# Gate matrices of a PEER layer: the one-hot rows that move, unweighted and contiguous, the weight in the stationary rows

### What is the reference?

```python
def peer_ffn(h, w_q, sub_k1, sub_k2, expert_u, expert_v):
    ...
    top_s, pos = lax.top_k(cand_s, PEER_TOPK)             # 16 of 256 candidates, for each of 8 heads
    idx = jnp.take_along_axis(cand_i, pos, axis=-1)       # expert = i1 * 128 + i2
    gates = jax.nn.softmax(top_s, axis=-1).astype(h.dtype)
    ...
    def expert_block(args):
        xb, eb, wb = args
        act = jax.nn.gelu(jnp.einsum('td,ted->te', xb, expert_u[eb]), approximate=False) * wb
        return jnp.einsum('te,ted->td', act, expert_v[eb])
```

### What was edited?

The weight moves to the stationary one-hot (i2). The moving one-hot (i1) is no longer multiplied, is laid out with each token's 128 values side by side, and is made by VectorE from `iotab` and the indices, both broadcast. The order on VectorE becomes: one-hot of i2, its product with the weight, one-hot of i1. Stationary reads keep their step of 8 elements. Sums, buffers and semaphores stay.

```diff
@@ gates
                         tl = (gi % 2) * 4 + tt
-                        oa = ohA[o % 3][:].rearrange("p (i t) -> p i t", t=OB)
                         ob = ohB[o % 3][:].rearrange("p (i t) -> p i t", t=OB)
-                        mm = e.matmul(bk(6 + gi % 2)[:, tt * 128:(tt + 1) * 128], lhsT=ob[:, :, tl], rhs=oa[:, :, tl], start=True, stop=True)
+                        mm = e.matmul(bk(6 + gi % 2)[:, tt * 128:(tt + 1) * 128], lhsT=ob[:, :, tl], rhs=ohA[o % 3][:, tl * 128:(tl + 1) * 128], start=True, stop=True)
@@ one_hots
-                        oa = ohA[og % 3][:].rearrange("p (i t) -> p i t", t=OB)
                         ob = ohB[og % 3][:].rearrange("p (i t) -> p i t", t=OB)
                         io = iorep[:].rearrange("p (i t) -> p i t", t=OB)
                         if part == 0:
                             ...
-                            me.step(e.tensor_tensor(out=oa, in0=io, in1=I1T[:, tk:tk + OB].unsqueeze(1).to_broadcast([128, 128, OB]), op=ALU.is_equal))
-                            mark["oa"] = me.n
+                            me.step(e.tensor_tensor(out=ob, in0=io, in1=I2T[:, tk:tk + OB].unsqueeze(1).to_broadcast([128, 128, OB]), op=ALU.is_equal))
+                            mark["ob"] = me.n
                         elif part == 1:
-                            e.wait_ge(s_dve, mark["oa"])
-                            e.tensor_tensor(out=oa, in0=oa, in1=WT[:, tk:tk + OB].unsqueeze(1).to_broadcast([128, 128, OB]), op=ALU.mult)
+                            e.wait_ge(s_dve, mark["ob"])
+                            e.tensor_tensor(out=ob, in0=ob, in1=WT[:, tk:tk + OB].unsqueeze(1).to_broadcast([128, 128, OB]), op=ALU.mult)
                         else:
-                            e.tensor_tensor(out=ob, in0=io, in1=I2T[:, tk:tk + OB].unsqueeze(1).to_broadcast([128, 128, OB]), op=ALU.is_equal).then_inc(v_oh, 1)
+                            e.tensor_tensor(out=ohA[og % 3][:].rearrange("p (t i) -> p t i", t=OB), in0=iotab[:].unsqueeze(1).to_broadcast([128, OB, 128]),
+                                            in1=I1T[:, tk:tk + OB].unsqueeze(2).to_broadcast([128, OB, 128]), op=ALU.is_equal).then_inc(v_oh, 1)
```

### Where does the old version spend its time?

The page is one execution under the profiler, slowest core; times in us unless marked ns, Lnnn a source line. Parts: engine busy times, 40 slices in busy tenths (PEclk is TensorE's granted clock), DMA queues, the critical chain, the costliest instruction groups (busy, mean ns, idle before and its releaser), DMA issues.

```text
span 3574.4 us, 63348 instructions; the slowest of 8 cores (3538.0 to 3574.4 us)
## 1 busy us (share of the span) xinstructions
PE 2980.5 (83%) x18388; PEld 1920.8 (54%) x18388; DVE 1861.1 (52%) x6701; ACT 1144.9 (32%) x2414; POOL 374.6 (10%) x476
## 2 busy tenths in 40 slices
PE   4886587632316789999999999999999999999998
PEld 2654243212202456666666666666666666666665
DVE  5753344320045676566566666665666656643211
ACT  3652364310002333333333332332333333333211
POOL 1343144431110000000000000000000000000000
PEclk9998698866667979999999999999999999999987
DMA  8993774579995437778877877887887887887886
GB/s 255 266 239 66 145 157 118 130 144 140 136 114 144 133 105 256 248 238 260 264 247 245 269 250 231 274 253 233 268 254 233 261 258 229 246 263 234 278 271 200
DMA packets 351089, 764.32 MB, mean 214 GB/s; under 512 B 42754, under 2 KB 43924, under 8 KB 344996
## 3 DMA queue, kind: packets, MB, share of 16 engines
q1 hardware_dynamic: 342564, 693.13, 62.0%
q0 software_dynamic: 8192, 67.13, 13.6%
HBM read 792.66 MB, written 101.71 MB: 250 GB/s over the span
## 4 chain that ended last, share of the span: by engine, by line
PE 65%; SPq 6%; DVE 3%; DMA 1%; another core or an unknown queue 1%; issue 1%; DVEq 0%; ACT 0%; POOLq 0%; POOL 0%; ACTq 0%
PE ps L1417 25%; PE ps L1434 25%; PE ps L1401 13%; SPq L1281 5%; PE ps L1370 1%; DMA arena<-wqT 1%; PE ps L1360 0%; SPq L1256 0%; DVE d_tr L1669 0%; DVE d_ssb L1607 0%; DVE d_x L1766 0%; DVE d_vv L1604 0%; DVE d_idx L1611 0%; DMA d_h2r<-h2s 0%
## 5 line engine op out<-in xcount | busy, mean ns | idle before, releaser
L1434 PE MATMUL ps<-d_vg,d_ga 128*128 128x512 bf16 x4096 | 1315.8, 391 | 19.1 <-DVE d_ga L1804 9.9
L1417 PE MATMUL ps<-d_h2tt,d_utg 128*128 128x256 bf16 x8192 | 1091.2, 277 | 0.2 <-ACT d_gl L1573 0.2
L1417 PEld LDWEIGHTS ps<-d_h2tt,d_utg 128*128 128x128 bf16 x8192 | 816.3, 100 | 312.4 <-issue 30.1
L1401 PE MATMUL ps<-d_ohA,d_ohB 128*128 128x128 bf16 x2048 | 757.3, 392 | 1.1 <-DVE d_ohB L1754 0.9
L1804 DVE TENSOR_TENSOR d_ga<-d_gl,arena 128x256 bf16<-128x256 bf16 x1024 | 304.9, 298 | 864.0 <-ACT d_gl L1573 838.6
L1573 ACT ACTIVATE d_gl<-ps 128x256 bf16<-128x256 f32 x1024 | 393.4, 384 | 925.6 <-PE ps L1417 905.7
L1434 PEld LDWEIGHTS ps<-d_vg,d_ga 128*128 128x128 bf16 x4096 | 403.9, 99 | 303.8 <-issue 56.5
L1528 ACT CAST arena<-ps 128x512 bf16<-128x512 f32 x512 | 300.1, 586 | 647.2 <-PE ps L1401 639.8
L1401 PEld LDWEIGHTS ps<-d_ohA,d_ohB 128*128 128x128 bf16 x2048 | 294.5, 145 | 185.0 <-issue 13.8
L1823 POOL TENSOR_TENSOR d_x<-d_x,d_x1l 128x1024 f32<-128x1024 f32 x16 | 40.6, 2555 | 2466.9 <-DVE d_x L1766 2466.9
L1370 PE MATMUL ps<-arena,d_h2r 128*128 128x512 bf16 x512 | 124.1, 401 | 97.6 <-DMA d_h2r<-h2s 97.6
(11 more groups left out here) (234 smaller groups left out, 2772.3 us busy)
## 6 DMA issues: line engine op xcount, KB each, us to landing
d_utg<-UTs SPq DMA_DIRECT2D x512, 512.0 KB, 5.4
d_vg<-Vbs SPq DMA_DIRECT2D x512, 512.0 KB, 4.8
UTs<-put POOLq DMA_DIRECT2D x128, 256.0 KB, 21.4
Vbs<-pv POOLq DMA_DIRECT2D x128, 256.0 KB, 23.7
f_ada<-ada_wT SPq DMA_DIRECT2D x48, 512.0 KB, 9.9
f_xt<-x_pre SPq DMA_DIRECT2D x24, 1024.0 KB, 10.3
scs<-d_x SPq DMA_DIRECT2D x52, 256.0 KB, 3.2
d_ssb<-scs SPq DMA_DIRECT2D x13, 1024.0 KB, 6.8
```

The costliest lines, as they stand in the source:

```text
L1401: mm = e.matmul(bk(6 + gi % 2)[:, tt * 128:(tt + 1) * 128], lhsT=ob[:, :, tl], rhs=oa[:, :, tl], start=True, stop=True)
L1417: mm = e.matmul(bk(4 + k % 2)[:, 0:TT], lhsT=uv[:, k % GRP, c8, :], rhs=h2v[:, c8, :], start=(c8 == 0), stop=(c8 == 7))
L1434: mm = e.matmul(bk(part), lhsT=ga[k % NGA][:, th * 128:(th + 1) * 128], rhs=vv_[:, k % GRP, dh * 512:(dh + 1) * 512], start=(i1 == 0), sto ...
```

### What were the times without the change?

| | |
|---|---|
| span of the slowest core (5), and of all cores | 3574.4 us; 3538.0 to 3574.4 us |
| mean granted clock of cores 0 to 3; of cores 4 to 7 | 0.917 to 0.919; 0.908 to 0.911 |
| PE, DVE, ACT, POOL busy | 83%, 52%, 32%, 10% of the span |
| chain that ended last: PE; the DMA queue of SP; DVE | 65%; 6%; 3% |
| of it, by line: `up` L1417; `down` L1434; gates L1401 | 25%; 25%; 13% |
| gate matmuls L1401 | x2048, 392 ns mean |
| their weight loads; those of `up` | 145 ns; 100 ns |
| `down` matmuls L1434, 512 columns; `up` L1417, 256 columns | 391 ns; 277 ns |
| mean HBM traffic over the span | 250 GB/s |

### Did it help?

Change in run time: -7.0%.

The kernel after takes 3318.32 us (median of four runs; 3316.21 to 3521.38), the kernel before 3606.4 us (four runs, one more than those shown above; 3564.58 to 3782.84). The ratio is 0.930, with a 95% interval of 0.927 to 0.933: 7% faster.

A forecast was written before the change was run, and what follows sets the result against it. TensorE was taken to bound the kernel from about 1340 us on. 3576 - 292 (gates) + 15 (VectorE) gave 3299 us at full clock; with part of the gain lost to the clock, 3470 us, range 3290 to 3690.

The forecast's parts named there:

- the gate matmul's moving read: Gates inside the steps: reading with a step of 8 elements costs 0.217 us per 128 columns; contiguous should need 0.054 us.
- The stationary read: Gate matmuls: the strided weight load stays, but hides behind the `down` ahead of it.
- the clock: Tiles with short gates: granted clock falls toward 0.81, giving back half the gain or somewhat more on the slowest core.
- the sum of 3299 us: Whole kernel at full clock: about 3576 - 292 + 15 = 3299 us.
- The gain inside the steps: 7 x 256 = 1,792 gates inside the steps: 0.163 us removed from each, 292 us, all on the path.
- the preparation of tile 0: Tile 0's gates: VectorE sets the pace, and 32 operations may add 10 to 19 us; 15 in the sum.
- the mean rate: Experts' stream: rises from 250 to about 290 GB/s, and 312 has been seen.
- its third operation: VectorE's one-hot of i1: repeating one index along the innermost axis takes up to 1.28 instead of 0.69 us.

### Why was the prediction right about the cause and too careful about the time?

**The main cause: the gate matmul's moving read.** The prediction said that a gate of 128 columns cost 0.217 us because its moving operand was read with a step of 8 elements, and that it would cost 0.054 us read side by side. Measured: 0.06 us from the gate's start to that of the next matmul. Two steps fell from 4.39 to 3.70 us, and seven tiles with gates brought 37.2 + 6 x 35.6 = 251 us of the 259 us between the two traces (means of the eight cores, 3560.4 and 3301.0 us). That it is this read and nothing else of the change was shown from both sides: with the step of 8 put back and the weight left in the stationary one-hot, a middle tile took 286.5 us, as before, instead of 250.9; with only the moving read changed in the kernel before, and no other work moved, the kernel took 0.920 of its time. The weight's move is there so that the moving one-hot can be made in one operation in its new layout; by itself it gives nothing.

The Trainium skill has a rule for this, in "Advanced Engine Details and Errata", section SBUF Cachelines: lines are of 16 bytes, at least two accesses should hit a line, and a different line for each access is penalised. A step of 8 bf16 elements is one line for each column, and the trace agrees: 0.217 us against 0.06.

**The stationary read kept its step and costs nothing**, as predicted. Its load takes 146 ns against 98 for a plain one, but it lies under the `down` ahead of it: the timeline has the gate 0.21 us behind that `down`, as an unhindered matmul would be.

**The step that failed: the clock.** The prediction came to 3299 us at full clock, and then added some 170 us since the granted clock would fall; so the 3470 us that it named are 152 us (4.6%) too long. Its ground was one stretch of one core: in the last tile of before, where no strided gates lie between the matmuls, core 5's clock fell from 1.00 to 0.81, so tiles with short gates would look the same. In the executions compared the clock did not fall in the tiles. In the profiled execution of after it is 1.00 over 1500 us of middle tiles and 0.97 to 1.00 in the last tile, and no core is at 0.81; and in the kernel with short gates and the least idle time, with only the read changed and half of the stream left out (TensorE idle for 29 of 1500 us), it is 1.00 too. Dense work on TensorE was not enough to bring the clock down. The trace of before could have told. Windows of its last tile, cores 4, 5, 6 and 7:

```profile
3440.00:3520.00 80.00, 79.21 (x450) 49.72 (x458) 11.11 (x38) 14.60 (x38) 0.00 (x0) 0.81 0.76 250
...
3440.00:3520.00 80.00, 80.00 (x459) 49.64 (x457) 11.12 (x38) 14.65 (x39) 0.00 (x0) 0.81 0.77 252
...
3440.00:3520.00 80.00, 77.55 (x536) 52.29 (x537) 12.86 (x44) 16.90 (x44) 0.00 (x0) 1.00 0.96 310
...
3440.00:3520.00 80.00, 77.58 (x538) 52.42 (x537) 13.12 (x45) 16.94 (x44) 0.00 (x0) 1.00 0.97 307
```

Six cores ran the same instructions at 0.94 to 1.00 and finished the tile in 232 to 235 us; only cores 4 and 5 were at 0.81 and took 258 and 259. One core was taken for all.

The six profiled executions even stand the other way round from the forecast. With the moving read put back to a step of 8, cores 2 and 3 were at 0.81 for most of the last tile (264 and 265 us) and cores 4 and 5 for its second half (252 and 248 us); in the four with a side-by-side read no core was at 0.81 from the first tile on. That is two executions against four, and no rule is shown by them. What decides when a core's clock falls no run here settles, nor whether it falls more often where the work is denser. Nor was the share of zeros varied: the stationary operand of `down` is nearly all zeros in every kernel here, since a token has 8 x 16 chosen experts of 16,384.

With the clock left out, the sum of 3299 us is 0.6% under the measured 3318. That it comes so close is partly luck, as the terms show below.

The Trainium skill, in "TensorE: Matmul & The Clock Gate", section Seeing it yourself, tells of a current limiter that takes a whole die to 13/16 (0.81) once three of its cores run dense matmuls. The traces have the same level, 0.81, but not the rule: in the last tile of before only two cores of die 1 are at it, and with the stream halved and the read changed all eight cores run dense tiles without it. For these executions the measurement decides.

**Two terms of the sum were off and partly cancelled.** The gain inside the steps was 41 us smaller than said, and the preparation of tile 0 came out 27 us better. Two differences that the sum did not have cancelled as well: between the slowest cores of the two traces the last tile became 27.6 us shorter, as core 5 of before had been at 0.81 there, and the first score matmul came 32.5 us later, ahead of anything that the change touches.

The gain inside the steps was put at 292 us and came out at 251. TensorE met waits that the sum did not have: a middle tile has 14.1 us over its 64 x 3.70, where before had 5.5 over 64 x 4.39. Of these, 4.6 us lie in the tile's first eight steps, where before lost 4.7. The rest is 9.6 us against 0.7, and the trace of after names both kinds, the product with G (`d_ga`) and the transfers of U (`d_utg`). Waits of PE on core 2 over 1500 us of tiles (engine, line waited for: us in total, times, longest us):

```profile
PE ps L1433 <- DVE d_ga L1803: 23.7, 25, 1.8
PE ps L1416 <- DMA d_utg<-UTs: 21.1, 24, 2.3
PE ps L1433 <- DVE d_x L1765: 6.5, 11, 0.9
```

In the same 1500 us core 5 of before waited 6.0 us for the product with G, 7.6 us for `d_x`, and never for U.

The transfers: at 287 GB/s the experts' stream has little room, and each extra load beside it (h2, scores, the residual stream) makes TensorE wait. A tile lost 4.6 us behind these loads; with half of the stream left out that went to 0.06 us, and the last tile from 231 to 224 us. The prediction had the mean rate right (290 GB/s said) and compared it with 312 GB/s, and so saw no wait; the bursts are what counts.

VectorE: busy for 63% of the time in the middle tiles before and for 79% after, it is overfull at steps 50 to 61, where the look-ups, the one-hots and the final scaling of the tile before fall together. Timeline of VectorE there, core 2, where it has no idle time for over 20 us but a wait of 0.17 us on its own result, and of PE (in brackets the idle time before, and what ended it):

```profile
2169.49 0.43 DVE L1668 TENSOR_TENSOR d_tr<-d_pr 128x512 bf16<-128x512 bf16 x1
2170.02 0.62 DVE L1668 TENSOR_TENSOR d_tr<-d_tr 128x256 bf16<-128x256 bf16 x2
2170.75 0.19 DVE L1668 TENSOR_TENSOR d_bk_<-d_tr 128x64 bf16<-128x64 bf16 x1
2170.86 1.28 DVE L1769 SCALAR_TENSOR_TENSOR d_x<-d_x,d_ss,d_fgr 128x1024 f32<-128x1024 f32 x1
2172.05 0.28 DVE L1803 TENSOR_TENSOR d_ga<-d_gl,arena 128x256 bf16<-128x256 bf16 x1
```

```profile
2172.49 0.38 PE L1433 MATMUL ps<-d_vg,d_ga 128*128 128x512 bf16 x1 [1.66 <-DVE d_ga L1803]
```

The product with G (L1803), for which `down` waits, stands in VectorE's queue behind look-up operations and the scaling (L1769); TensorE idles for 1.66 us until it comes. Steps 54 to 61 lose 4.0 us of a tile, and the longer one-hot operation accounts for 1.2 of them: with only the read changed and the short operation kept they still lose 2.8, and 2.6 with half of the experts' stream left out as well. Before, over 4.39 us for two steps, they lost 0.4. The rest is thus the shorter step, which leaves VectorE less time for the same work.

The preparation of tile 0 was put at +15 us, since VectorE would set the pace and its third operation grow. The operation grew as sized (up to 1.28 us said, 1.22 measured), but the stage became 12.0 us shorter. VectorE had not set the pace alone: before, it waited 25.5 us there for TensorE, whose strided gates were the slower (the page of before has that on the line of the first one-hot operation).

```profile
L1748 DVE TENSOR_TENSOR d_ohA<-d_iorep,d_I1T 128x1024 bf16<-128x1024 bf16 x256 | 177.5, 694 | 26.2 <-PE ps L1401 25.5
```

Now TensorE waits 23.7 us for VectorE (the gates' line of the page of after). With only the read changed and the short operation kept the stage is 24.2 us shorter than before, so the longer operation gives 12.2 us of that back. The 12.0 us themselves hold some scatter: with the step of 8 put back the stage took 318 us, 6 less than before. The sign was wrong because only the added cost was counted in this stage, and not the 256 gates made there.

The growth itself, 685 to 1218 ns, is in line with the Trainium skill, "Advanced Engine Details and Errata", section 2x-1p Requirements, which wants a unit step in the innermost dimension of 16-bit operands: the repeated index has a step of 0.

### What carries over to other kernels?

Look at the cost of a matmul by its distance to the next start, and compare it with a matmul of as many columns read side by side: here 128 columns at the price of 512 were a fault of the layout, and mending it was worth a slower operation on an engine with room. When the step gets shorter, look not at mean busy shares but at the steps where another engine's work or an extra load is bunched: there the new waits appear. Before a fall of the clock goes into a sum, look whether the other cores show it in the same stretch.

### What did the runs show of the hardware?

- A stationary operand read with a step of 8 bf16 elements loads in 146 ns instead of 98, a moving one with that step makes 128 columns cost 0.217 us instead of 0.06: a factor of 1.5 on one side and of nearly 4 on the other.
- Two cores of a die can be granted 0.81 of the clock while the other two, with the same work, have 1.00: the last tile of before took 258 and 259 us on cores 4 and 5, 232 and 233 us on cores 6 and 7. With the step of 8 put back, cores 2 and 3 fell together, and 116 us later cores 4 and 5.
- An is_equal of 1024 bf16 elements takes 1218 ns with one operand repeated along the innermost axis, 685 ns with it repeated along a middle one (8 elements innermost).
